# State space loop with joined scans, diagonal skip product and gate units inside it; compression by token blocks between the key/value units

## What was changed

In the state space loop the four products that turn the inputs become two of double width, the eight scans of 256 become two of 1024 (the factor is written by ScalarE as a full row with a zero at the start of each of the four parts), and the four products that turn back become two. The skip term becomes one more TensorE product with a diagonal matrix that ScalarE writes, accumulated with the outputs; ScalarE takes GELU of each round's output from PSUM, and the first two of the four gate units are accumulated row by row inside the loop. The barriers in both stages are gone.

In the key/value stage the bias tables come after the first unit, and the compression after the fourth. Its two halves of 64 rows become one product of 128 rows: VectorE writes zero-filled halves of the sources and a second copy shifted by 16 tokens; the token blocks are the loaded (stationary) operand with 63 columns and the weights are streamed, so the hidden values come out by blocks and are transposed back. Squares, norms, value transposes and the compressed keys' norm move into the first steps of `ffn1_1` (`kv_rest`), and the 16 copies of the keys go from ScalarE's DMA queue to GpSimd's.

```diff
@@ -883,7 +886,11 @@
             mm.then_inc(sem("unit_done"), 1)
     for p in range(5):
+        if p == 4 and name == "ffn1_1":
+            pe.wait_ge(*event("kv_read"))
         step(p)
+        if name == "ffn1_1":
+            kv_rest(p)
     with pe.Fori(0, loop_rounds(blocks)) as i:
         for p in range(5, 11):
             step(p, i)
...
@@ -986,6 +993,20 @@
...
 pe.wait_ge(sem("bt"), 1)
+def glu_row(k):
+    pe.wait_ge(sem("y_gelu"), k + 1)
+    for u in range(2):
+        n = UN["glu"] + u
+        if k == 0:
+            arrived(n)
+        for t in range(2):
+            mm = pe.matmul(half(6 + u, t), tile(n, k * 2 + t), big(YB + k * TOK, TOK), start=(k == 0 and t == 0),
+                           stop=(k == KT - 1), skip_group_check=True)
+        if k == KT - 1:
+            mm.then_inc(sem("unit_done"), 1)
 for k in range(KT + 2):
     if k < KT:
@@ -1001,68 +1022,82 @@
         kk = k - 2
         pe.wait_ge(sem("rotated"), kk + 1)
         if kk > 1:
-            pe.wait_ge(sem("y_out"), kk - 1)
+            pe.wait_ge(sem("y_gelu"), kk - 1)
+        pe.wait_ge(sem("s5_scalar"), 2 * kk + 2)
+        pe.matmul(bank[4 + kk % 2][:, 0:TOK], big(D_DIAG + kk % 4 * P, P), H[:, kk * TOK:(kk + 1) * TOK],
+                  start=True, stop=False, skip_group_check=True)
         for j in range(4):
             pr = 4 * kk + j
-            for q, c in enumerate((0, 1, 2, 2)):
+            for q, c in enumerate((0, 2, 2, 1)):
...
-                               big(rot(kk)[q] + j * TOK, TOK), start=(q == 0), stop=(q == 3))
+                               big(rot(kk)[q] + j * TOK, TOK), start=False, stop=(q == 3), skip_group_check=True)
         mm.then_inc(sem("y_ps"), 1)
-pe.wait_ge(sem("y_gelu"), 1)
...
+        if kk:
+            glu_row(kk - 1)
+glu_row(KT - 1)
+for u in range(2, 4):
+    cols_unit(UN["glu"] + u, lambda t: half(u - 2, t), src=BIG, src_off=YB)
+norm(7, 4)
 ffn2("ffn2_0")
 norm(8, 0)
-for u in range(6):
...
+def kv_rest(p):
...
+    if p == 0:
+        pe.wait_ge(*event("kv_sq"))
+        for i in range(2):
+            mm = pe.matmul(bank[4 + i][:, :], half_ones, big(KSQ + i * 512, 512), start=True, stop=True)
+        mm.then_inc(event("kv_sum")[0], 1)
+        pe.wait_ge(*event("kc_sq"))
+        pe.matmul(bank[6][:, 64:64 + KCW], half_ones, SM[:, 128:128 + KCW], start=True, stop=True)\
+            .then_inc(event("kc_sum")[0], 1)
+        turn_values(6, bank[7]).then_inc(event("kv_vt")[0], 1)
+    elif p == 2:
+        pe.wait_ge(*event("kv_ms"))
+        turn_values(10, bank[4]).then_inc(event("kv_vt1")[0], 1)
+def turn_values(t0, o):
     for n in range(NT):
         for m in range(2):
-            mm = pe.transpose(bank[2 + i][:, (n * 2 + m) * P:(n * 2 + m + 1) * P],
...
+            mm = pe.transpose(o[:, (n * 2 + m) * P:(n * 2 + m + 1) * P], big(KV + (t0 + m) * TOK + n * P, P), ident)
+    return mm
+def kv_unit(u):
+    cols_unit(UN["kv"] + u, lambda t: half(u, t), normed=None if u else 8)
+kv_unit(0)
+pe.matmul(bank[6][0:QH, 0:256], par("rel_bias", 16, pn=32), con("onehot", 256, 255, pn=32), start=True, stop=True)
 for n in range(NT):
     for c in range(NCMP):
...
+for u in range(1, 4):
+    kv_unit(u)
 pe.wait_ge(sem("w1_here"), 32)
 pe.wait_ge(*event("cmp_src"))
 for i in range(2):
-    for hf in range(2):
...
+    for s in range(32):
+        mm = pe.matmul(bank[6][0:ROWS, i * P:(i + 1) * P],
+                       view(BIG, SRCD[i] + (s // 16) * 1024 + s % 16, [[16, ROWS]]),
+                       big(W1 + i * 4096 + s * P, P), start=(s == 0), stop=(s == 31))
 mm.then_inc(event("hid_ps")[0], 1)
+kv_unit(4)
 pe.wait_ge(*event("hid"))
-pe.matmul(bank[7][:, 0:4 * NCMP], par("w2_k", 128), SM[:, 0:4 * NCMP], start=True, stop=True)
+for i in range(2):
+    mm = pe.transpose(bank[7][:, i * 64:i * 64 + ROWS], big(HID_A + i * P, P, 0, ROWS), con("ident", ROWS, pn=ROWS))
+mm.then_inc(event("hid_t_ps")[0], 1)
+kv_unit(5)
+pe.wait_ge(*event("hid_t"))
+pe.matmul(bank[6][:, 0:ROWS], par("w2_k", 128), SM[:, 0:ROWS], start=True, stop=True)
 for g in range(4):
-    x = (2 + g % 2) * 2 * NCMP + (g // 2) * NCMP
-    mm = pe.matmul(bank[7][0:NCMP, 128 + g * 64:128 + (g + 1) * 64], SM[:, x:x + NCMP], par("w2_v", 64),
+    x = 64 + ((g % 2) * 2 + g // 2) * 16
+    mm = pe.matmul(bank[6][0:NCMP, 128 + g * 64:128 + (g + 1) * 64], SM[:, x:x + NCMP], par("w2_v", 64),
                    start=True, stop=True)
 mm.then_inc(event("cmp_ps")[0], 1)
-pe.wait_ge(*event("kc_sq"))
...
 ffn2("ffn1_1")
...
@@ -1871,56 +1907,40 @@
 lk(ins)
 ve.nop().then_inc(sem("bt"), 1)
-def s5_out(k):
...
+lk(ve.memset(view(SM, MAG, [[TOK, 4], [1, 1]]), 0.0))
 for k in range(KT):
     ve.wait_ge(sem("bu"), k + 1)
...
-    t1, t2 = (YR, YI) if k < 3 else rot(k - 2)[:2]
+    a, b = (YR, YI) if k < 3 else rot(k - 2)[:2]
     if 0 < k < 3:
         ve.wait_ge(sem("rotated"), k)
     if k >= 3:
         ve.wait_ge(sem("y_ps"), k - 1)
         ve.wait_ge(sem("scanned"), k)
-    pairs = [[TOK, 4], [1, TOK]]
...
+    both = view(PS, 0, [[TOK, 2], [512, 4], [1, TOK]])
+    c, s = (view(BIG, area + k * 1024, [[0, 2], [TOK, 4], [1, TOK]]) for area in (TC, TS))
...
+    tt(view(BIG, VR, [[1024, 2], [TOK, 4], [1, TOK]]), both, c, ALU.mult)
+    tt(view(BIG, a, [[b - a, 2], [TOK, 4], [1, TOK]]), both, s, ALU.mult).then_inc(sem("bu_read"), 1)
     ve.wait_ge(sem("bu_read"), k + 1)
-    lk(tt(big(vr, 1024), big(vr, 1024), big(t1, 1024), ALU.add))
...
+    tt(big(VR, 1024), big(VR, 1024), big(b, 1024), ALU.add)
+    lk(tt(big(VI, 1024), big(VI, 1024), big(a, 1024), ALU.subtract))
     if k >= 3:
         ve.wait_ge(sem("rotated"), k)
-    for j in range(4):
...
+    ve.wait_ge(sem("s5_scalar"), 2 * k + 1)
+    ve.tensor_tensor_scan(big(YR, 1024), SM[:, MAG:MAG + 1024], big(VR, 1024), 0.0, ALU.mult, ALU.add)
+    ve.tensor_tensor_scan(big(YI, 1024), SM[:, MAG:MAG + 1024], big(VI, 1024), 0.0, ALU.mult, ALU.add)\
+        .then_inc(sem("scanned"), 1)
     ve.wait_ge(sem("scanned"), k + 1)
-    c, s = big(TC + k * 1024, 1024), big(TS + k * 1024, 1024)
+    c, s = (view(BIG, area + k * 1024, [[0, 2], [1, 1024]]) for area in (TC, TS))
+    y = view(BIG, YR, [[1024, 2], [1, 1024]])
     to = rot(k)
-    tt(big(to[0], 1024), c, big(YR, 1024), ALU.mult)
-    tt(big(to[1], 1024), s, big(YI, 1024), ALU.mult)
+    tt(view(BIG, to[0], [[to[1] - to[0], 2], [1, 1024]]), c, y, ALU.mult)
     if k:
         ve.wait_ge(sem("y_ps"), k)
-    tt(big(to[2], 1024), s, big(YR, 1024), ALU.mult)
...
@@ -1930,24 +1950,6 @@
 ffn2("ffn2_0", 0)
...
-for u in range(6):
-    ve.wait_ge(sem("unit_done"), UN["kv"] + u + 1)
...
@@ -1955,45 +1957,82 @@
...
-lk(ve.tensor_scalar(big(KSQ, 512), bank[0][:, :], 1 / 64, EPS, ALU.mult, ALU.add))
...
+def kv_copy(u):
+    ve.wait_ge(sem("unit_done"), UN["kv"] + u + 1)
+    return ve.tensor_copy(big(KV + u * 512, 512), bank[u][:, :])
+for i, pos in enumerate(("pos_k", "pos_v")):
+    for hf in range(2):
+        c = POSM + (2 * i + hf) * 32
+        ins = ve.tensor_scalar(SM[:, c:c + 32], par(pos, 32), con("half_ones", 1, 64 * hf), None, ALU.mult)
+lk(ins)
+kv_copy(0)
...
 for n in range(NT):
...
-ve.wait_ge(*event("cmp_ps"))
...
+lk(kv_copy(1))
+for i in range(2):
+    ve.memset(big(SRCD[i] + 1024 + 496, 16), 0.0)
+    for var in range(2):
+        for hf in range(2):
+            ins = ve.scalar_tensor_tensor(view(BIG, SRCD[i] + var * 1024 + hf * 512, [[16, 32 - var], [1, 16]]),
+                                          view(BIG, KV + i * 512 + 16 * var, [[16, 32 - var], [1, 16]]),
+                                          con("half_ones", 1, 64 * hf),
+                                          view(SM, POSM + (2 * i + hf) * 32 + 16 * var, [[0, 32 - var], [1, 16]]),
+                                          ALU.mult, ALU.add)
+ins.then_inc(event("cmp_src")[0], 1)
+for u in range(2, 5):
+    kv_copy(u)
+ve.wait_ge(*event("hid_t_ps"))
+ve.tensor_copy(view(SM, 0, [[64, 2], [1, ROWS]]), view(bank[7], 0, [[64, 2], [1, ROWS]])).then_inc(event("hid_t")[0], 1)
+lk(kv_copy(5))
+kc = big(KC, KCW)
+def kv_rest(p):
+    if p == 0:
+        tt(big(KSQ, 512), big(KV + 4 * TOK, 512), big(KV + 4 * TOK, 512), ALU.mult)
+        tt(big(KSQ + 512, 512), big(KV + 8 * TOK, 512), big(KV + 8 * TOK, 512), ALU.mult).then_inc(event("kv_sq")[0], 1)
+        ve.wait_ge(*event("cmp_ps"))
+        for hf in range(2):
+            ins = ve.tensor_copy(view(BIG, KC + hf * NCMP, [[2 * NCMP, 2], [1, NCMP]]),
+                                 view(bank[6], hf * 32, [[16, 2], [1, NCMP]]))
+        lk(ins)
+        ve.tensor_copy(BIG[0:NCMP, VC:VC + 256], bank[6][0:NCMP, 128:384])
+        tt(SM[:, 128:128 + KCW], kc, kc, ALU.mult).then_inc(event("kc_sq")[0], 1)
+    elif p == 1:
+        ve.wait_ge(*event("kv_sum"))
+        ve.tensor_scalar(big(KSQ, 512), bank[4][:, :], 1 / 64, EPS, ALU.mult, ALU.add)
+        ve.tensor_scalar(big(KSQ + 512, 512), bank[5][:, :], 1 / 64, EPS, ALU.mult, ALU.add)\
+            .then_inc(event("kv_ms")[0], 1)
```

(184 more changed lines are left out.)

14 lines of the change are left out of this document (removed).

## The computation

```python
def _s5_mixer(u, ...):                       # 64 groups of 16 channels, 64 states each
    bu_re = jnp.einsum('bsgh,gph->bsgp', ug, bb_re)
    bu_im = jnp.einsum('bsgh,gph->bsgp', ug, bb_im)
    _, _, x_re, x_im = lax.associative_scan(combine, (la_re, la_im, bu_re, bu_im), axis=1)
    y = (jnp.einsum('bsgp,ghp->bsgh', x_re, c_re) - jnp.einsum('bsgp,ghp->bsgh', x_im, c_im)
         + d_skip * ug)
    y = jax.nn.gelu(y.reshape(bsz, seq, D_MODEL))
    return y * jax.nn.sigmoid(y @ w_glu)

def _shared_kv(h, ...):
    kv = (_rmsnorm(h, kv_norm) @ w_kv).reshape(bsz, seq, 2 * N_BRANCH_2, N_KV_HEADS, HEAD_DIM)
    n_cmp = (seq - CMP_LEN) // CMP_STRIDE + 1          # 15 blocks of 32 tokens, 16 apart
    blk = jnp.arange(n_cmp)[:, None] * CMP_STRIDE + jnp.arange(CMP_LEN)[None, :]
    def compress(src, pos, w1, w2):
        blocks = src[:, blk] + pos[None, None, :, None, :]
        hid = jax.nn.gelu(jnp.einsum('bclgd,ldh->bcgh', blocks, w1))
        return jnp.einsum('bcgh,hd->bcgd', hid, w2)
    k_cmp = _rmsnorm(compress(kv[:, :, 0], cmp_pos_k, cmp_k_w1, cmp_k_w2), k_norm_cmp)
    v_cmp = compress(kv[:, :, 1], cmp_pos_v, cmp_v_w1, cmp_v_w2)
    k_slc = _rmsnorm(kv[:, :, 2], k_norm_slc)
    v_slc = kv[:, :, 3]
    k_win = _rmsnorm(kv[:, :, 4], k_norm_win)
    v_win = kv[:, :, 5]
```

## The kernel as it stood

| what | before |
|---|---|
| median of three executions | 3466.1 us |
| the profiled execution: time, span | 3466.2 us, 3464.4 us |
| TensorE (PE) busy, share of the span | 3227.1 us, 93% |
| VectorE (DVE) busy, share of the span | 2329.4 us, 67% |
| ScalarE (ACT) busy, share of the span | 1579.3 us, 46% |
| ScalarE's copy of one unit (high part), mean | 1917 ns |
| mean granted TensorE clock over the span | 0.951 |

### Its profile

How to read it: one execution, slowest core, us unless ns; L and a number is a source line. 1 busy time by engine, 2 the same in 40 slices (tenths; PEclk the granted TensorE clock), 3 DMA queues, 4 the chain that set the end, 5 groups by cost and what they waited for, 6 DMA issues and landing times. The chain is left out here.

```text
span 3464.4 us, 51523 instructions
## 1 busy us (share of the span) xinstructions
PE 3227.1 (93%) x20810; PEld 2897.1 (84%) x20810; DVE 2329.4 (67%) x2668; ACT 1579.3 (46%) x1543; POOL 103.5 (3%) x102
## 2 busy tenths in 40 slices
PE   6999999999997899999999999997469998998999
PEld 6989899999986788787787887896259988996799
DVE  7976388756743588888788886697954432447344
ACT  3444144435431577677677775332014302434343
POOL 0003000000300000000000000000000000000000
PEclk8999999999998999999999999998689986999999
DMA  8630388534112499999899998353025532541253
GB/s 325 259 134 1 124 322 307 219 134 170 62 39 84 176 367 362 340 363 364 328 367 363 370 366 314 110 182 121 0 97 182 182 124 72 184 170 48 74 184 131
DMA packets 130667, 703.22 MB, mean 203 GB/s; under 512 B 11040, under 2 KB 16432, under 8 KB 74672
## 3 DMA queue, kind: packets, MB, share of 16 engines
q1 hardware_dynamic: 118672, 650.30, 51.4%
q0 software_dynamic: 6368, 47.19, 3.4%
q10 hardware_dynamic: 5440, 3.17, 0.4%
HBM read 698.50 MB, written 1.07 MB: 202 GB/s over the span
## 5 line engine op out<-in xcount | busy, mean ns | idle before, releaser
L1180 DVE TENSOR_TENSOR ring_low<-ring,parts 128x2048 fp32r<-128x2048 f32 x570 | 1297.4, 2288 | 391.7 <-ACT parts L2100 366.0
L478 PE MATMUL banks<-parts 128*128 128x256 f32 (+1 forms) x3712 | 1170.3, 315 | 45.7 <-DVE tail_parts L1180 26.0
L479 PE MATMUL banks<-tail_parts,parts 128*128 128x256 f32 x3744 | 1061.5, 284 | 0.0
L2100 ACT ACTIVATE parts<-ring 128x2048 fp32r<-128x2048 f32 x234 | 448.4, 1917 | 817.2 <-PE banks L480 726.8
L480 PE MATMUL banks<-parts,ring_low 128*128 128x256 f32 x2816 | 797.5, 283 | 0.0
L478 PEld LDWEIGHTS banks<-parts 128*128 128x128 f32 x3712 | 707.9, 191 | 87.9 <-issue 48.5
L2171 ACT ACTIVATE parts<-ring 128x2048 fp32r<-128x2048 f32 x336 | 644.5, 1919 | 234.9 <-DMA ring<-in_wall 218.1
L479 PEld LDWEIGHTS banks<-tail_parts,parts 128*128 128x128 f32 x3744 | 711.7, 190 | 1.9 <-issue 1.9
L480 PEld LDWEIGHTS banks<-parts,ring_low 128*128 128x128 f32 x2816 | 537.1, 191 | 0.0
L479 PE MATMUL banks<-ring_low,parts 128*128 128x512 f32 x896 | 355.0, 396 | 0.0
L480 PE MATMUL banks<-parts,tail_parts 128*128 128x512 f32 x896 | 352.6, 393 | 0.0
(11 more groups left out here) (402 smaller groups left out, 3592.6 us busy)
## 6 DMA issues: line engine op xcount, KB each, us to landing
ring<-in_wall SPq DMA_DIRECT2D x616, 1024.0 KB, 6.4
big<-in_wall POOLq DMA_DIRECT2D x40, 1024.0 KB, 5.8
big<-in_w_k POOLq DMA_DIRECT2D x1, 2048.0 KB, 8.3
big<-in_w_v POOLq DMA_DIRECT2D x1, 2048.0 KB, 14.1
big<-bias_table ACTq DMA_DIRECT2D x2, 1024.0 KB, 6.9
constants<-in_con SPq DMA_DIRECT2D x1, 1249.5 KB, 8.7
x<-in_x SPq DMA_DIRECT2D x1, 1024.0 KB, 6.4
big<-big ACTq DMA_DIRECT2D x16, 64.0 KB, 2.0
```

The lines of the kernel that those rows point to most:

```text
L478: pe.matmul(o, high, in_high, start=start, stop=False, **kw)
L479: pe.matmul(o, high, in_low, start=False, stop=False, **kw)
L1180: return ve.tensor_tensor(out, a, b, op)
L2100: act(parts(w_high(room, n), UNIT), ring[n % RING][:, :], ACT.Copy).then_inc(sem("w_high"), 1)
```

## Measured

The kernel now needs 1.4% less time.

The changed kernel takes 3416.53 us (median of four executions, 3408.5 to 3419.96) against 3467.06 us before: a ratio of 0.9855, 95% interval 0.9843 to 0.9867, or about 50 us less. The forecast was 3411 us. The profiled execution after took 3419.96 us with a span of 3418.2 us, at a mean granted clock of 0.958.

What follows compares the result with a forecast made beforehand. TensorE was taken to bound most of the kernel, VectorE the state space rounds. Terms: 54 us saved, 17 given back, 18 saved, sum 55 us, hence 3411 us, range 3394 to 3430.

Steps and rivals of the forecast that it cites:

- key/value stage: Norms, transposes, bias products, compression and stage end, behind the six units: 78 us becomes 24, so 54 us fall away.
- The compression, forecast at 15 us: Key/value stage: 64 full-depth products between units at full clock, 15 us, where the compression before stood at 53 us.
- the unbroken run between units: Key/value stage: units were at clock 1.00 before and no pause is put between them, so the clock should stay up.
- The bias products, forecast at 7 us: Key/value stage: the bias products at full clock take 7 us.
- the end of the stage: Key/value stage: 7 us ended it before; besides compression and bias products, the rest was put at 2 us.
- The work given back in the next feed-forward layer, forecast at 17 us: Next feed-forward layer: TensorE waits 9 us with small products after its first unit, about 6 before the fifth, 2 elsewhere.
- 2 us elsewhere: Next feed-forward layer: TensorE's waits other than after the first unit and before the fifth, 2 of the 17 us.
- The state space layer, forecast at 18 us: State space loop and the gate units behind it: 18 us saved, 6 in eight rounds and 12 behind the loop.
- The eight rounds: State space loop: diagonal product takes away 0.48 us, joined scans and products some 0.6; 0.8 survives a round, 6 us in all.
- The end behind the loop: Behind the state space loop: two of four gate units go, half of 27.9 us, less two remaining rows: 12 us.
- the lower clock in the joined stretch: Slower case: units take 82 instead of 41 us, compression 30, rounds bound by TensorE; about 3480 us; chance of slower 0.04.

## Review

### Why the prediction was right, and where its steps missed

The main cause of the 50 us is the new form of the compression's products: 64 products, each over 63 token blocks and all 128 rows, in place of 128 products over 30 blocks and 64 rows. With the old products put back at the new place the kernel took 3455.3 us instead of 3416.5, and in the traces the key/value stage and the layer behind it took 34.3 us more. The state space layer gives 19.8 us. The rest of the regrouped key/value work gives nothing by itself: with the old products in place the key/value stage and the layer behind it take 326.5 us, against 321.8 before, so it costs 4.7 us. -34.3 - 19.8 + 4.7 is about -49 us; measured were -50.5 between the medians. Within the state space layer, and for the barriers and the key copies on GpSimd's queue, no run took the parts of the change apart.

**The compression, forecast at 15 us: 14.2 us.** The passes halve, from 256 to 128 (two to a product), and one takes 0.11 us instead of 0.20. The products before (first line) and after, with the count of passes, the shortest, median and longest in ns (neighbours overlap), and the first and last start:

```profile
L1049 PE MATMUL banks<-big x256: 396/396/417, 2846.8 to 2898.8; 64*128 64x30 f32 x128
L1084 PE MATMUL banks<-big x64: 272/272/375, 2813.3 to 2820.3; 128*63 128x128 f32 x64
L1084 PE MATMUL banks<-big,tail x64: 272/273/273, 2820.4 to 2827.3; 128*63 128x128 f32 x64
```

At the shorter pass 256 would take 28.4 us, so of the 38 us between 52.3 and 14.2, 14 are the count and 24 the length of a pass; counted the other way round, with 128 passes at the old length, 26 are the count and 12 the length. The length goes with the granted clock: 1.00 with 63 blocks a pass, whichever operand is loaded (exchanged: 14.1 us, 1.00) and at both places tried (behind all six units: 14.2 us, 1.00); a mean of 0.50 to 0.65 with 30 blocks a pass, at 64 rows (47.2 us) and at 128 (49.2 us), both put behind a unit at 1.00. The old products' pass is as short while the clock lasts: put behind a unit, their first 47 passes ran at 1.00 in 5.1 us, 0.11 us each, and those behind them at the lower level in 0.19 to 0.20 us. So what the new form brings is the halved count and a clock that stays up. The prediction gave the full clock to the unbroken run between units ("no pause is now put between them"). That reason was wrong: the old products, put between the same units, had no pause either, and the clock fell. The 15 us came true by the new form, which the prediction did not name as what holds the clock, and in that it was lucky. Two of the change's own ideas, the place between units rather than behind them and the loaded token blocks, are worth nothing in this stage. With the weights loaded instead, the whole kernel took 7 us more, but in its trace that time lies in the unchanged attention layer, from a cause that stays open. What is not settled is what in the products of 30 blocks lets the clock fall.

**The bias products, forecast at 7 us: 11 us.** Same wrong reason, in the term that it mis-sized: 60 passes of 16 columns now stand behind a unit at 1.00 without a gap, and still take 10.95 us at 0.61. The three units behind them, which the prediction left at full clock, began at the lower level and took 23.4 us at 0.89; at the 6.9 us of a unit before, they would have taken 20.7. Part of these two misses was made up by the compression and the end of the stage, and the key/value stage gave 50.2 instead of 54 us.

**The work given back in the next feed-forward layer, forecast at 17 us: 20.5.** Right in kind. TensorE waits 5.6 us for the squares behind the first unit and then runs 4.6 us of small products (forecast 9 together); it waits 5.6 us before the fifth (forecast 6). The miss lies in what was put at 2 us elsewhere. Most clearly it left out the lower clock behind such a wait. The fifth unit, by stretch, in the wait and after it:

```profile
2885.00:2890.50 5.50, 0.00 (x0) 0.00 (x0) 4.18 (x4) 2.43 (x2) 0.00 (x0) 0.70 0.54 191
2890.50:2898.10 7.60, 7.59 (x51) 7.60 (x52) 0.00 (x0) 0.00 (x0) 0.00 (x0) 0.77 0.01 2
```

It takes 7.6 us where the unit before the wait took 5.7. The Trainium skill's page "TensorE: Matmul & The Clock Gate" (section "HAM oscillation — how this bites in real kernels") tells of idle gaps of TensorE after which the work runs at half the clock: the trace agrees here, with 0.77 over that unit. Its rule is to leave no such gaps. Here that was not enough: in the old products the clock fell to 0.63 and 0.50 with TensorE busy for all of the 47.2 us. Put ahead of the layer the same work costs 15.4 us, so moving it inside lost 5 us: the layer's VectorE comes to the squares only after it has subtracted the low part of the next unit, which itself waits for ScalarE's copy of that unit, and TensorE, in its fixed order, waits for both.

**The state space layer, forecast at 18 us: 19.8.** The eight rounds gave 7.3 us, 127.6 from the first product to the last turn instead of 134.9 (forecast 6, as it feared waits of VectorE for TensorE; these stayed below 0.3 us, in single rounds). The end behind the loop, up to the last gate product, went from 37.6 to 25.2 us, 12.4 (forecast 12), since only two of four gate units are left there. These splits are read from the two traces alone.

**The range.** The three terms (key/value stage, work given back, state space layer) missed by 4, 3.5 and 2 us, the first two against the change and the third for it, so about 49 of the forecast 55 us are seen in these stages; the executions of the changed kernel scatter over 11 us, 3408.5 to 3419.96, and the unchanged first part alone differs by 4.7 us between the two traces. The way in which it could have ended slower, the lower clock in the joined stretch, came only in the 11 us of bias products and the start of the units behind them. Its price of 3480 us held some 13 us for rounds bound by TensorE, beyond the 41 for the units and 15 for the compression; no run shows that term.

### What to carry to other kernels

When many small products share weights or inputs, try to fold them into fewer, fuller passes, even if half of what is multiplied is zeros; here that was worth 34 us, and neither of two places behind a unit nor the choice of the loaded operand made a difference to the stage. Work moved into a layer that is bound by a chain of three engines need not be hidden there: look up in the trace who waits for the moved work, and compare with the plain order, which here was 5 us better. Joining VectorE operations over the same elements gave little here, some 0.6 us of a round of 16.9, as VectorE had no idle time to lose.

### What the runs showed of the hardware that was not expected

TensorE's granted clock fell from 1.00 to 0.63 and 0.50 with TensorE busy throughout, in products of 30 streamed columns, and to 0.61 in products of 16. The same loaded weights at the same depth held 1.00 with 63 streamed columns. Loading 128 columns of weights and streaming 63 token blocks, or loading 63 blocks and streaming 128 columns, took the same 0.11 us a pass. In one execution of the kernel with full depth and old count the whole program took 11271.86 us, with TensorE busy 11137.9 us while VectorE's busy time was the usual one (2336.8 us); its cause is open.
